# Sums over 16 ranks as trees of half-precision additions, and 16 instead of 20 blocks of U split with GpSimd's help

## The chip, the core and the metric

The kernel runs on one core of one Trainium2 chip. The metric is the device time of one execution in microseconds (us). Five engines run their own instruction streams and meet at semaphores: PE (TensorE, matrix products), DVE (VectorE), ACT (ScalarE), POOL (GpSimd) and SP, which here only issues loads.

## The reference

A two-layer decoder step over 288 tokens (256 of a new sequence, 32 of eight decoding sequences), width 1024. Layer 0 mixes with an S5 state space model, layer 1 with HGRN2; each is followed by a PEER mixer, a layer of 16384 one-neuron experts of which every token uses 8 heads x 16. The part that the change touches is PEER's routing:

```python
s1 = einsum('thd,nd->thn', q[..., :128], keys1)      # 128 scores per token and head
s2 = einsum('thd,nd->thn', q[..., 128:], keys2)
v1, i1 = top_k(s1, 16);  v2, i2 = top_k(s2, 16)
cand = v1[..., :, None] + v2[..., None, :]           # 256 candidates
sc, pos = top_k(cand, 16)
idx  = take_along_axis(i1 * 128 + i2 (as a 16x16 table), pos)
gate = softmax(sc)
out  = sum_k gelu(u_tab[idx] . x) * gate * v_tab[idx]
```

## The kernel before

**PEER as dense products.** For the 256 new tokens the kernel doesn't fetch rows. It streams all of U (128 blocks of 128x1024) and multiplies every block with x, then all of V. A weight block is split into a high and a low half-precision part, and a block takes three passes of eight products (`three_passes`, L290 to L292): 24 matmuls of 256 columns. Each layer therefore runs query projection (`wq`, 16 blocks), U (128 blocks), V (128 blocks) on PE.

**Two names for U.** U's first `UA` = 20 blocks are the segment `ua`, the other 108 the segment `ub` (`SEGMENTS`). For both, ACT makes the high parts in two halves (`split_hi`, L229). The low parts of `ua` are made by POOL, also in two halves (`split_lo`, L240; `BY_POOL`), for which ACT first scales the block (L221). Those of `ub` are made by DVE in one instruction (`split_lo_whole`, L249). After a block's products ACT applies Gelu from PSUM into `act3` (L1539).

**Routing, while `ua` runs.** DVE spends the time of `ua` on routing for the new tokens: the best 16 of each score list (`peer_topk_dve`), the 54 candidates (`peer_pairs_dve`, L1400 to L1405), and then the two indices of each of the 256 picks per token row. `peer_first_dve` and `peer_second_dve` (L1423 to L1443) compare each position with 16 starts, multiply the comparison with 16 steps, and add over the 16 ranks. There are three such sums: L1430 (`row_start`), L1438 and L1443 (`e12`), each one `tensor_reduce` of 128x4096 half-precision values to 128x256. `softmax_end` (L1453 to L1455) follows. All of this is one queue on DVE, in that order, nearly every instruction waiting for the one before it (`cnt.link`).

**The meeting point.** PE's queue holds: the blocks of `ua`, then six transposes (`peer_tr_pe`, L1515) that wait for the softmax (`pgt`), then the blocks of `ub`. DVE's queue holds: routing, softmax, then the low parts of the first two blocks of `ub`. So no block of `ub` begins before routing has ended. ACT makes the exponential for the softmax (L1500) among its Gelu blocks, at the first block of the last trip of `ua`; a trip is four blocks (`RING`).

**After it.** `ub` starts with `G0` = 3 trips during which DVE prepares gates and one-hot tables in the gaps (L1490 to L1495, L1694, L1704), up to block `GA` = UA + 4 G0 = 32. Blocks 32 to 127 run in bodies of 12 blocks with four groups of one-hot products (L1641), and DVE works through the routing of the 32 decoding tokens one part a body (`peer_sample_dve`, parts 0 to 6; parts 4 and 5 call `peer_first_dve` and `peer_second_dve` again, on 128x512 values).

Of the kernel before, what the change touches and what calls it, by code (L numbers as in the profile page):

```python
# [12 lines left out]
ALU = mybir.AluOpType  # L13
AX = mybir.AxisListType
# [19 lines left out]
PH, NK, TK = 8, 128, 16  # L34
# [13 lines left out]
UNSC = 1.0 / (SC * SC)  # L48


UA = 20
SEGMENTS = [("glu", 16), ("wq0", 16), ("ua0", UA), ("ub0", NK - UA), ("v0", NK), ("win", 32), ("wout", 8),
            ("wq1", 16), ("ua1", UA), ("ub1", NK - UA), ("v1", NK)]
FIRST, _n = {}, 0
# [49 lines left out]
def build(nc, t_in, t_out):  # L104
    with ExitStack() as ctx:
# [73 lines left out]
        def zbank(k, n=T):  # L179
            return ps[:, 4 + k, 0:n]  # L180
# [9 lines left out]
        def block_used(eng, name, i, k):  # L190

            eng.wait_ge(used, i * 2 * RING + 2 * (FIRST[name] + k + 1))
# [66 lines left out]
        def per_block(eng, name, split, post, a=0, b=None, ahead=0, following=()):  # L259


            trips = N_BLOCKS[name] // RING
            b = trips if b is None else b

            def body(i, first, last):
                for k in range(RING):
                    if split and not (last and k >= 2):
                        split(eng, name, i, k + 2)
                    elif split and k - 2 < len(following):
                        split(eng, following[k - 2], 0, k - 2)  # L270
                    post(i, k, first)
            if split and a == 0:
                for k in range(ahead, 2):
                    split(eng, name, 0, k)
            if a == 0:
                body(0, True, trips == 1)
                a = 1
            end = b - 1 if b == trips else b
            if a + 1 == end:
                body(a, False, False)  # L280
            elif a < end:
                with eng.Fori(a, end) as i:
                    body(i, False, False)
            if b == trips and a < b:
                body(trips - 1, False, True)
# [306 lines left out]
        def s5_root_act(act):  # L592
            act.wait_ge(s5_ss, 1)
            nc.scalar.activation(rstd4, ps[:, 0, 0:N4], ACT.Sqrt, bias=epsc[:, 0:1], scale=1.0 / D).then_inc(s5_std, 1)
# [556 lines left out]
        act3 = big[:, 0:TAIL].rearrange("p (j t) -> p j t", j=NK)  # L1151
        GROUPS = TP // GT
        UBT = (NK - UA) // RING
        G0 = 3
        GA = UA + G0 * RING
        TRIPS, PER = 3, 4
        BODIES = GROUPS // PER
        SPOTS = [0, 3, 6, 9]
        assert G0 + BODIES * TRIPS == UBT and PER * BODIES == GROUPS

# [38 lines left out]
        NS = 2 * NK  # L1199
        main = Ranks(UA * TP, 2 * PH)  # L1200
        samp = Ranks(TAIL + D, QH)
# [130 lines left out]
        def states_out(eng, L):  # L1332

            for o_ in ((out_s5,), (out_hgp, out_hgs))[L]:
                eng.wait_ge(o_, 16)
# [72 lines left out]
        def ranks(r, a):  # L1408
            return a.rearrange("p (n a) -> p n a", a=TK)

        def heads(r, a):
            return a.rearrange("p (h k a) -> p h k a", h=r.nh, k=TK)

        def ranks2(r, a):
            return a.rearrange("p n (a d) -> p n a d", d=2)

        def peer_first_dve(v, cnt, r):

            vv = nc.vector
            L_ = cnt.link  # L1420
            n, pair, byhead = r.n, [P, r.n, TK // 2, 2], [P, r.nh, TK, TK]
            pos = r.posu.rearrange("p h k -> p (h k)")
            L_(vv.tensor_copy(r.pos2, pos[:, :, None].to_broadcast([P, n, 2])))  # L1423
            L_(vv.tensor_tensor(ranks2(r, ranks(r, r.past)), r.pos2[:, :, None, :].to_broadcast(pair),
                                ranks2(r, starts[:, None, :].to_broadcast([P, n, TK])), ALU.is_ge))
            cnt.add(vv.tensor_tensor(ranks(r, r.picked[0]), ranks(r, r.past), steps[:, None, :].to_broadcast([P, n, TK]),
                                     ALU.mult))
            L_(vv.tensor_tensor(heads(r, r.picked[1]), heads(r, r.past), r.key_steps[:, :, None, :].to_broadcast(byhead),
                                ALU.mult))
            L_(vv.tensor_reduce(r.row_start, ranks(r, r.picked[0]), AX.X, ALU.add))  # L1430

        def peer_second_dve(v, cnt, r):

            vv = nc.vector
            L_ = cnt.link
            n, pair, byhead = r.n, [P, r.n, TK // 2, 2], [P, r.nh, TK, TK]
            cnt.add(vv.tensor_tensor(r.col2, r.pos2, r.row_start[:, :, None].to_broadcast([P, n, 2]), ALU.subtract))
            L_(vv.tensor_reduce(r.e12[:, 0], ranks(r, r.picked[1]), AX.X, ALU.add))  # L1438
            L_(vv.tensor_tensor(ranks2(r, ranks(r, r.here)), r.col2[:, :, None, :].to_broadcast(pair),
                                ranks2(r, iota_h[:, None, 0:TK].to_broadcast([P, n, TK])), ALU.is_equal))  # L1440
            L_(vv.tensor_tensor(heads(r, r.picked[2]), heads(r, r.here),
                                r.idh[:, 1, :, None, 2:TK + 2].to_broadcast(byhead), ALU.mult))
            L_(vv.tensor_reduce(r.e12[:, 1], ranks(r, r.picked[2]), AX.X, ALU.add))  # L1443

        def peer_softmax_dve(v, cnt, L):

# [51 lines left out]
        def peer_exp_act(act, L):  # L1498
            act.wait_ge(psh[L], 1)
            nc.scalar.activation(main.gate, main.gate, ACT.Exp).then_inc(pex[L], 1)  # L1500
# [5 lines left out]
        def peer_tr_pe(pe, L):  # L1506

            pe.wait_ge(pgt[L], 1)
            pe.wait_ge(pss[L], 2 * PH)
            pe.wait_ge(pst, 2 * L + 2)  # L1510
            gate = main.gate.rearrange("p h k -> p (h k)")
            for j in range(2):
                for m in range(3):
                    src = (main.e12[:, m] if m < 2 else gate)[:, j * P:(j + 1) * P]
                    nc.tensor.transpose(ps[:, m, j * P:(j + 1) * P], src, ident[:, :]).then_inc(ptr[L], 1)  # L1515

        def peer_u_pe(pe, L, part, a=0, b=None):

            if part == "ua":
                pe.wait_ge(pq[L], 32)  # L1520
            off = 0 if part == "ua" else UA

            def free(i, k, first):

                if not (first and part == "ua"):
                    pe.wait_ge(pge[L], i * 4 + (off + k - 3))
            project(pe, f"{part}{L}", free, None, a, b, n=TP)

        def peer_u_act(act, L, part, a=0, b=None, exp_at=None):

            if part == "ua":
                states_out(act, L)
            off = 0 if part == "ua" else UA

            def post(i, k, first):
                block_used(act, f"{part}{L}", i, k)
                if exp_at is not None and k == exp_at:
                    peer_exp_act(act, L)
                nc.scalar.activation(act3[:, ds(i * RING + (off + k), 1), :].rearrange("p o t -> p (o t)"), zbank(k, TP),  # L1539
                                     ACT.Gelu, scale=UNSC).then_inc(pge[L], 1)  # L1540
            per_block(act, f"{part}{L}", split_hi, post, a, b, ahead=2,
                      following=[f"ub{L}" if part == "ua" else f"v{L}"] * 2)
# [65 lines left out]
        def trip_of(d, kk):  # L1608
            return d * TRIPS + (G0 + kk // RING), kk % RING

# [344 lines left out]
        def hg_lb_act(act):  # L1955
            act.wait_ge(hg_lbm, 2)
            for k in (1, 2):
                nc.scalar.activation(lt[k], lt[k], ACT.Exp).then_inc(hg_lbe, 1)
# [461 lines left out]
        def _(pe):  # L2420
# [5 lines left out]
            for L in range(2):  # L2426
# [3 lines left out]
                peer_tr_pe(pe, L)  # L2430
                peer_u_pe(pe, L, "ub", 0, G0)
                peer_ug_pe(pe, L)
# [6 lines left out]
        @block.scalar  # L2439
        def _(act):  # L2440
            act.wait_ge(s_const, 10)
            s5_params_act(act)
            s5_early_act(act)
            s5_root_act(act)
            s5_diagonal_act(act)
            s5_prepare_act(act)
            s5_loop_act(act)
            glu_act(act)
            for L in range(2):
                norm_act(act, 2 * L + 1, f"wq{L}")  # L2450
                peer_query_act(act, L)
                peer_u_act(act, L, "ua", 0, 4)
                peer_u_act(act, L, "ua", 4, 5, exp_at=0)
                peer_u_act(act, L, "ub", 0, G0)
                peer_ug_act(act, L)
                peer_v_act(act, L)
                norm_act(act, 2 * L + 2, "win" if L == 0 else None)
                if L == 0:
                    hg_lb_act(act)
                    hg_act(act)  # L2460
# [113 lines left out]
```

## Time and profile before

| | us |
|---|---|
| runs shown: median (lowest to highest) of 3 | 2026.27 (2024.35 to 2026.5) |
| the profiled execution, its own time | 2027.03 |
| its span, first to last instruction | 2025.3 |
| PE busy | 1857.4 (92% of the span) |
| DVE busy | 1661.6 (82%) |
| ACT busy | 1244.7 (61%) |
| POOL busy | 428.9 (21%) |

The span of a profile is cut into instructions with a start, a length and, in brackets, the idle time of the engine in front of it and what ended it. Where rows are merged, "x2" is their number, and the length runs from the first start to the last end. Matmuls are pipelined: one is 0.27 us long, and the next starts about 0.11 us after it. The share of busy time is a mean over stages with different limits; the stage around the change is read by itself.

### The profile page before, as it was taken

To read this page: it belongs to the slowest core of one execution; us is meant where nothing else is said; L and a number is where in the kernel's file an instruction comes from. 1 tells how busy PE (TensorE), PEld (TensorE's weight loads), DVE (VectorE), ACT (ScalarE), POOL (GpSimd) and SP (SyncE) were. 2 spreads that over 40 slices of the span, in tenths; PEclk is the share of its full clock that TensorE was granted. 3 is DMA by queue.
4 is the path that set the end of the run, shared out by engine and by line. 5 is a ranking of instruction groups with operands and counts; after the bars stand their busy time and mean duration, and the time that the engine had idled before them with its cause. 6 is when DMAs were issued, how large, how long until landed. Compare 5 with 4: busy or idle time off the path is not lost. (4 is left out here: it accounts for less than half of the span.)

```text
span 2025.3 us, 51494 instructions
## 1 busy us (share of the span) xinstructions
PE 1857.4 (92%) x19196; PEld 1618.1 (80%) x19196; DVE 1661.6 (82%) x3232; ACT 1244.7 (61%) x2548; POOL 428.9 (21%) x383
## 2 busy tenths in 40 slices
PE   4359898999999999999999878989999999999997
PEld 4357677888889888888777756778888888888886
DVE  8895688788898788799777876887888988887996
ACT  7535786565655555655666657865666555555564
POOL 4410675000000122133100006760000001221330
PEclk9559999999999999999999689999999999999999
DMA  2014355555556788799755043455555567887994
GB/s 81 36 33 152 107 157 163 181 175 177 175 179 212 257 297 301 263 322 340 249 192 158 11 167 115 149 167 186 176 176 176 183 200 261 305 297 258 331 338 149
DMA packets 107624, 397.68 MB, mean 196 GB/s; under 512 B 12848, under 2 KB 12848, under 8 KB 106992
## 3 DMA queue, kind: packets, MB, share of 16 engines
q1 hardware_dynamic: 88560, 319.84, 46.9%
q0 software_dynamic: 18944, 76.33, 12.2%
q8 instruction: 66, 1.08, 0.2%
q14 instruction: 54, 0.44, 0.1%
HBM read 389.92 MB, written 6.19 MB: 196 GB/s over the span
## 5 line engine op out<-in xcount | busy, mean ns | idle before, releaser
L229 ACT ACTIVATE wsp<-ring 128x512 f16<-128x512 f32 x1200 | 751.1, 630 | 637.8 <-PE ps L292 615.7
L290 PE MATMUL ps<-hs,wsp 128*128 128x256 f16 (+1 forms) x2672 | 739.0, 277 | 28.8 <-POOL wsp L240 14.3
L291 PE MATMUL ps<-hs,wsp 128*128 128x256 f16 (+1 forms) x2672 | 738.9, 277 | 0.0
L292 PE MATMUL ps<-hs,wsp 128*128 128x256 f16 (+1 forms) x2672 | 738.9, 277 | 0.0
L290 PE MATMUL ps<-hT,wsp 128*128 128x256 f16 x2048 | 558.3, 273 | 6.3 <-DVE hT L1801 6.3
L291 PE MATMUL ps<-hT,wsp 128*128 128x256 f16 x2048 | 558.2, 273 | 0.0
L292 PE MATMUL ps<-hT,wsp 128*128 128x256 f16 x2048 | 558.2, 273 | 0.0
L242 DVE SCALAR_TENSOR_TENSOR wsp<-ring,wsp 128x512 f16<-128x512 f32 x624 | 416.8, 689 | 152.7 <-ACT wsp L229 150.7
L249 DVE SCALAR_TENSOR_TENSOR wsp<-ring,wsp 128x1024 f16<-128x1024 f32 x216 | 264.3, 1224 | 102.6 <-ACT wsp L229 98.2
L290 PEld LDWEIGHTS ps<-hs,wsp 128*128 128x128 f16 x2672 | 262.1, 98 | 74.4 <-POOL wsp L240 12.1
L292 PEld LDWEIGHTS ps<-hs,wsp 128*128 128x128 f16 x2672 | 262.1, 98 | 39.4
L291 PEld LDWEIGHTS ps<-hs,wsp 128*128 128x128 f16 x2672 | 262.1, 98 | 38.6
L1560 POOL DMA_INDIRECT big<-in_rows,small x64 | 73.7, 1152 | 890.3 <-DVE small L1482 531.8
L290 PEld LDWEIGHTS ps<-hT,wsp 128*128 128x128 f16 x2048 | 200.6, 98 | 30.0 <-DVE hT L1801 6.9
L292 PEld LDWEIGHTS ps<-hT,wsp 128*128 128x128 f16 x2048 | 200.4, 98 | 23.2
L291 PEld LDWEIGHTS ps<-hT,wsp 128*128 128x128 f16 x2048 | 200.4, 98 | 23.1
L240 POOL TENSOR_TENSOR wsp<-ring,wsp 128x512 f16<-128x512 f32 x144 | 184.0, 1296 | 125.5 <-ACT wsp L229 124.2
L1560 POOL DMA_INDIRECT big<-in_v,small x64 | 90.8, 1419 | 213.2 <-DVE big L1590 136.9
L1801 DVE TENSOR_TENSOR hT<-big,hT 128x256 f16<-128x256 f32 x256 | 107.2, 419 | 0.0
L1787 ACT ACTIVATE hT<-big 128x256 f16 (+1 forms) x256 | 102.1, 399 | 1.1 <-DVE big L1720 1.1
L1704 DVE TENSOR_TENSOR shared<-shared,hT 128x1024 f16<-128x1024 f16 x128 | 82.5, 685 | 0.0
L1590 DVE SCALAR_TENSOR_TENSOR big<-big,small 128x1024 f32<-128x1024 f32 x62 | 79.3, 1279 | 0.0
(323 smaller groups left out, 1956.6 us busy)
## 6 DMA issues: line engine op xcount, KB each, us to landing
ring<-in_v SPq DMA_DIRECT2D x256, 512.0 KB, 4.8
ring<-in_ub SPq DMA_DIRECT2D x216, 512.0 KB, 3.5
ring<-in_ua SPq DMA_DIRECT2D x40, 512.0 KB, 3.5
ring<-in_wq SPq DMA_DIRECT2D x32, 512.0 KB, 3.5
ring<-in_win SPq DMA_DIRECT2D x32, 512.0 KB, 3.5
ring<-in_glu SPq DMA_DIRECT2D x16, 512.0 KB, 3.7
big<-in_hgs POOLq DMA_DIRECT2D x1, 4096.0 KB, 14.0
ring<-in_wout SPq DMA_DIRECT2D x8, 512.0 KB, 3.6
```

The costliest lines, as they stand in the source:

```text
L229: nc.scalar.activation(wsp[:, k % 2, 0, cols], ring[:, k, cols], ACT.Copy, scale=scale).then_inc(hi_ready, 1)
L240: nc.gpsimd.tensor_tensor(lo, w, hi, ALU.subtract).then_inc(lo_pool, 1)
L242: nc.vector.scalar_tensor_tensor(out=lo, in0=w, scalar=SC, in1=hi, op0=ALU.mult, op1=ALU.subtract).then_inc(lo_dve, 1)
L249: nc.vector.scalar_tensor_tensor(out=wsp[:, k % 2, 1, :], in0=ring[:, k, :], scalar=SC, in1=wsp[:, k % 2, 0, :], op0=ALU.mult, op1=ALU.sub ...
L290: nc.tensor.matmul(out, w_hi, hi, start=start, stop=False, **kw)
L291: nc.tensor.matmul(out, w_hi, lo, start=False, stop=False, **kw)
L292: return nc.tensor.matmul(out, w_lo, hi, start=False, stop=stop, **kw)
L1560: nc.gpsimd.indirect_dma_start(rows[n % BUFS], None, table, bass.IndirectOffsetOnAxis(ap=idx[:, n % SLOTS:n % SLOTS + 1], axis=0)).then_in ...
L1590: ins = nc.vector.scalar_tensor_tensor(out=acc, in0=r, scalar=w, in1=acc, op0=ALU.mult, op1=ALU.add)
L1704: ins = vv.tensor_tensor(paired(hot2g[:, f]), paired(hot2), gates[:, q, f, :, None, :].to_broadcast(pair), ALU.mult)
L1787: nc.scalar.activation(asp[:, k % 2, 0, :], act_block(i, k), ACT.Copy).then_inc(pah[L], 1)
L1801: nc.vector.tensor_tensor(asp[:, k % 2, 1, :], act_block(i, k), asp[:, k % 2, 0, :], ALU.subtract).then_inc(pal[L], 1)
```

## The change

The three sums over 16 ranks, for the new tokens and for the decoding ones, are made by a new function instead of `tensor_reduce`: three half-precision additions in place, of 8, 4 and 2 ranks to as many others, and a fourth from the last two ranks into the fp32 result. Each waits for the one before. `UA` becomes 16 and `G0` becomes 4, so `GA` stays 32. The exponential stays at the first block of the last trip of `ua`, which is now block 12. Nothing else changes.

```diff
-UA = 20
+UA = 16
-        G0 = 3
+        G0 = 4
+        def sum_ranks(cnt, r, out, a):
+            w = TK
+            while w > 2:
+                w //= 2
+                cnt.link(nc.vector.tensor_tensor(ranks(r, a)[:, :, 0:w], ranks(r, a)[:, :, 0:w],
+                                                 ranks(r, a)[:, :, w:2 * w], ALU.add))
+            cnt.link(nc.vector.tensor_tensor(out[:, :, None], ranks(r, a)[:, :, 0:1], ranks(r, a)[:, :, 1:2], ALU.add))
-            L_(vv.tensor_reduce(r.row_start, ranks(r, r.picked[0]), AX.X, ALU.add))
+            sum_ranks(cnt, r, r.row_start, r.picked[0])
-            L_(vv.tensor_reduce(r.e12[:, 0], ranks(r, r.picked[1]), AX.X, ALU.add))
+            sum_ranks(cnt, r, r.e12[:, 0], r.picked[1])
-            L_(vv.tensor_reduce(r.e12[:, 1], ranks(r, r.picked[2]), AX.X, ALU.add))
+            sum_ranks(cnt, r, r.e12[:, 1], r.picked[2])
-                peer_u_act(act, L, "ua", 0, 4)
-                peer_u_act(act, L, "ua", 4, 5, exp_at=0)
+                peer_u_act(act, L, "ua", 0, 3)
+                peer_u_act(act, L, "ua", 3, 4, exp_at=0)
```

## Rows read from the trace of the kernel before

**Rows 1.** PE in order of time, layer 0, last matmul of `ua` to `ub`

```profile
339.67 0.42 PE L292 MATMUL ps<-hs,wsp 128*128 128x256 f16 x1
340.46 0.88 PE L1515 MATMUL ps<-ident,big 128*128 128x128 f32 x6 [0.37 <-DVE big L1455]
341.69 0.27 PE L290 MATMUL ps<-hs,wsp 128*128 128x256 f16 x1 [0.35 <-DVE wsp L249]
```

**Rows 2.** the same place in layer 1

```profile
1351.05 0.88 PE L1515 MATMUL ps<-ident,big 128*128 128x128 f32 x6 [0.54 <-DVE big L1455]
```

**Rows 3.** DVE in order of time, layer 0, end of the routing and first blocks of `ub`

```profile
307.53 1.40 DVE L1405 TENSOR_TENSOR big<-big 128x256 f32<-128x256 f32 x1
...
313.44 3.13 DVE L1426 TENSOR_TENSOR big<-big,steps 128x4096 f16<-128x4096 f16 x1
...
319.77 4.42 DVE L1430 TENSOR_REDUCE big<-big 128x256 f32<-128x4096 f16 x1
324.23 1.54 DVE L1437 TENSOR_TENSOR big<-big 128x512 f16<-128x512 f16 x1
325.69 4.41 DVE L1438 TENSOR_REDUCE big<-big 128x256 f32<-128x4096 f16 x1
330.13 2.29 DVE L1439 TENSOR_TENSOR big<-big,iota_h 128x4096 f16<-128x4096 f16 x1
332.46 2.29 DVE L1441 TENSOR_TENSOR big<-big 128x4096 f16<-128x4096 f16 x1
334.78 4.42 DVE L1443 TENSOR_REDUCE big<-big 128x256 f32<-128x4096 f16 x1
...
339.98 0.42 DVE L1455 TENSOR_TENSOR big<-big 128x256 f32<-128x256 f32 x1
...
353.09 1.23 DVE L249 SCALAR_TENSOR_TENSOR wsp<-ring,wsp 128x1024 f16<-128x1024 f32 x1 [0.79 <-ACT wsp L229]
355.71 1.23 DVE L249 SCALAR_TENSOR_TENSOR wsp<-ring,wsp 128x1024 f16<-128x1024 f32 x1 [0.79 <-ACT wsp L229]
```

**Rows 4.** DVE in order of time, layer 1, the one length that differs

```profile
1342.22 3.12 DVE L1441 TENSOR_TENSOR big<-big 128x4096 f16<-128x4096 f16 x1
```

**Rows 5.** POOL in order of time, layer 0, low halves of `ua` from block 11

```profile
304.86 2.28 POOL L240 TENSOR_TENSOR wsp<-ring,wsp 128x512 f16<-128x512 f32 x2 [0.33 <-ACT wsp L229]
307.50 2.46 POOL L240 TENSOR_TENSOR wsp<-ring,wsp 128x512 f16<-128x512 f32 x2 [0.35 <-ACT wsp L229]
310.10 4.33 POOL L240 TENSOR_TENSOR wsp<-ring,wsp 128x512 f16<-128x512 f32 x2
314.38 6.36 POOL L240 TENSOR_TENSOR wsp<-ring,wsp 128x512 f16<-128x512 f32 x2
317.55 5.43 POOL L240 TENSOR_TENSOR wsp<-ring,wsp 128x512 f16<-128x512 f32 x3
```

**Rows 6.** ACT in order of time, layer 0, Gelu of block 12, a table load

```profile
313.21 0.37 ACT L1539 ACTIVATE big<-ps 128x256 f32 x1
...
329.94 1.28 ACT L1539 ACT_TABLE_LOAD   x1
```

**Rows 7.** DVE in order of time, layer 0, decoding tokens, part 5 of the routing

```profile
565.70 0.22 DVE L1437 TENSOR_TENSOR big<-big 128x64 f16<-128x64 f16 x1
565.84 0.68 DVE L1438 TENSOR_REDUCE big<-big 128x32 f32<-128x512 f16 x1
566.55 0.43 DVE L1439 TENSOR_TENSOR big<-big,iota_h 128x512 f16<-128x512 f16 x1
```

**Rows 8.** PE's waits in total between 1500 and 1690 us (us, times, longest)

```profile
PE ps L290 <- DVE wsp L249: 3.0, 3, 1.2
```

**Rows 9.** busy time by stretch: PE, PEld, DVE, ACT, POOL, granted clock, DMA

```profile
333.00:337.00 4.00, 1.09 (x11) 1.00 (x12) 3.97 (x2) 2.33 (x6) 3.57 (x2) 1.00 0.15 60
337.00:340.50 3.50, 3.13 (x17) 1.96 (x14) 3.40 (x5) 1.00 (x2) 0.00 (x0) 0.51 0.44 150
...
1224.55:1227.97 3.42, 3.42 (x15) 1.88 (x16) 3.42 (x9) 3.42 (x8) 0.00 (x0) 0.50 0.49 153
```

## The prediction, made before the changed kernel ran

> **What bounds the kernel now.** I first read the busy shares: PE 92%, DVE 82%, so PE's queue sets the time except where PE waits. Nearly all the later waits are short; the stage that the change touches is the one where PE and DVE meet, so I read PE in order of time there. In layer 0 PE's last matmul of `ua` ends at 339.67 + 0.42 = 340.09, and it then waits 0.37 us for the end of the softmax (L1455) and 0.35 us more for the first low part (L249); the first block of `ub` starts at 341.69 [rows 1]. In layer 1 PE waits 0.54 us at the same place [rows 2]. So both chains arrive almost together: PE with 20 blocks, DVE with its routing. What ends last is DVE, by less than half a microsecond. Then DVE in order of time [rows 3]: from L1430 to L1443 every instruction starts when the one before has ended. This queue has no slack. In it the three sums last 4.4 us each, 13.25 together, of the 20.63 us from 319.77 to the softmax's end at 340.40.
>
> From there PE works at its own pace: DVE's L249 of `ub` come every 355.71 − 353.09 = 2.62 us, and DVE waits 0.79 us in front of each for ACT, which waits for PE [rows 3]. Whatever moves the first block of `ub` therefore moves the end of the kernel.
>
> **Part 1: four blocks go from the cover to the path.** The four blocks 16 to 19 used to run on PE while DVE routed. With `UA` = 16 PE reaches the transposes four blocks earlier and stands, and the four blocks come after the routing, in the stage of 2.62 us a block. That costs 4 x 2.62 = 10.48 us a layer, less whatever the routing ends earlier. DVE's four added L249 (1.23 us each) lie in the 2.62 us of a PE block: trip four of `G0` has no table work left, so they are hidden. ACT loses four scalings (L221) and POOL eight halves a layer; neither ends anything. The break-even is plain: routing must end 10.48 us earlier in each layer.
>
> **Part 2: the trees.** No half-precision addition of this shape is in the trace; the nearest rows are the half-precision products and comparisons. 128x4096 takes 2.29 us (L1439), 128x512 takes 0.43 us (L1439 of the decoding tokens) [rows 3, 7]. These give (2.29 − 0.43) / 3584 = 0.52 ns an element and 0.16 us fixed. A tree's steps write 2048, 1024, 512 and 256 elements: 1.22, 0.69, 0.43 and 0.42 us. The last has an fp32 result, so I take the 0.42 us of the fp32 L1455 with the same 256. Linked instructions start about 0.04 us after the end of the one before (330.13 + 2.29 to 332.46). A tree is 2.76 + 4 x 0.04 = 2.92 us. A `tensor_reduce` takes 4.44 to 4.46 us to the next start. Undisturbed, a tree gains 1.54 us. If the strided pieces ran at half that rate, as the fp32 L1455 does (0.42 us for 256 is 1.04 ns an element), a tree would be 2.29 + 1.22 + 0.69 + 0.42 + 0.16 = 4.78 us, 0.33 us more than the reduce; I take the former, since L1439 also reads broken patterns (two elements repeated) at 0.52 ns.
>
> **Part 3: POOL and DVE hold each other up.** L1426 takes 3.13 us, L1439 with the same shape takes 2.29 when POOL is idle; and POOL's halves, 1.14 us alone (304.86: two in 2.28), take about 3.2 us beside them (314.38: two in 6.36) [rows 3, 5]. They take turns, and DVE pays 0.85 us for each turn. Beside L1430, a reduce, the remaining halves ran at 1.1 us (three in 5.43, of which the first lasted 3.2) and the reduce kept its 4.42 us. So a reduce is not disturbed by POOL and a two-input instruction is. The Trainium skill, page SBUF — State Buffer, section Who interferes with whom, says that a Vector instruction with two SBUF inputs contends with GpSimd's reads and that `tensor_reduce` on trn2 never does; by that rule the trees are exposed where the reduces were not, and these rows agree.
>
> Is POOL still busy at the first tree? Up to block 11 (the row at 304.86) POOL has done 24 halves. From 307.50 there are 2 + 2 + 2 starts up to 317.55, so halves 31 and 32, block 15, are the last two of the three at 317.55: they run from 320.75 to 322.98 [rows 5]. With `UA` = 16 they are POOL's last work, and they fall on the first tree. Its first three additions each wait a turn: 1.22 + 0.69 + 0.43 + 3 x 0.85, then 0.42, with gaps 5.47 us, against 4.46 for the reduce: 1.01 us lost. After that DVE is alone: L1437, 1.46 us to the next start with a POOL half beside it, loses that turn, a gain of 0.85; the second and third trees gain 1.52 and 1.54. Layer 0: routing ends 0.85 + 1.52 + 1.54 − 1.01 = 2.90 us earlier. In layer 1 L1441 takes 3.12 instead of 2.29 us, with POOL beside it [rows 4]; that 0.83 goes too: 3.73 us. Together 6.63.
>
> **Part 4: the exponential.** It moves to block 12 in ACT's queue. It waits for L1405, which is done at 308.93 [rows 3], 4.3 us before ACT gets there (block 12's Gelu, 313.21). Its two table loads of 1.28 us [rows 6] delay block 15's high part, which POOL doesn't take before 320.75. No cost; with the cover gone it would be some 3 us (two loads and the exponential) on PE, which by part 1 stands for longer anyway.
>
> **Part 5: the clock.** POOL's last half, held by two additions, will end about 324.5; PE's half block takes 1.3 us after it, so PE stands from about 326 to the transposes at 337.5 (340.40 − 2.90), some 11 us. After 4 us in which PE was busy for only 1.09, the granted clock was 0.51 for 3.5 us; in layer 1 there is a stretch of 3.42 us at 0.50 that was full of work [rows 9]. 0.5 is the 1.2 GHz level. So the first blocks of `ub` will run at half speed: I take one stretch of 3.4 us with half of it lost, 1.7 us a layer; between 0 and 3.4.
>
> **Part 6: the decoding tokens.** A 128x512 sum takes 0.71 us to the next start (565.84 to 566.55) [rows 7]. A tree there is 256, 128, 64 and 32 elements: by 0.16 + 0.52 ns about 0.29, 0.23, 0.19 and 0.18, with gaps 1.05 us (the 64-element L1437 is 0.22). Loss 0.34 us, three a layer. PE waits for L249 in just these bodies, up to 1.2 us [rows 8], so I put all of it on the path: 1.0 us a layer; between 0 and 1.7, the steps at half the rate.
>
> **The sum**, on the profiled execution's 2027.03 us (0.76 over the median of the runs shown): 20.96 (blocks) − 6.63 (routing) + 3.4 (clock) + 2.0 (decoding tokens) = +19.7, 2046.7 us.
>
> **Bounds.** Lowest: no tree ever meets POOL, 3 x 1.54 + 0.85 = 5.5 and 6.3 us gained, no clock loss, no decoding loss: +9.2, 2036. Highest: trees at half the rate, the first one against POOL (3 x 0.33 + 2.55 − 0.85 = 2.7 and 1.9 us lost), clock 6.8, decoding 3.4: 20.96 + 4.6 + 6.8 + 3.4 = +35.8, 2063.
>
> **The rivals.**
> - *The first tree doesn't meet POOL* (POOL gets through before it, or the short additions slip in between). Then the routing gains 11.8 in all and the sum is +14.6, 2041.6 us. For: block 15 is only two halves. Against: the half before them ends 1 us after the tree starts, so both are still to come [rows 3, 5].
> - *The strided additions run at half the rate.* Routing loses 4.6 in all, decoding about 3: 20.96 + 4.6 + 3.4 + 3 = +32, 2059 us. For: the trace has no addition with rows of 8, 4 or 2 out of 16. Against: the comparisons with broken inner patterns. The Trainium skill, page Vector Engine (DVE) Microarchitecture Reference, section 5.1, asks only for 16-bit values, step 1 and more than one element in a row, which the first three additions meet; no run here shows it yet.
> - *Not slower: the lock goes away altogether.* If POOL, with less to do, were through with block 15 before L1405, DVE would save about 0.85 us (L1405 even 1.40 − 0.42) on five more instructions, L1405 to L1428, besides the 5.5 and 6.3 us: 9.8 and 10.6 us a layer, the price of the four blocks. With PE standing only shortly there is no clock loss: 20.96 − 20.4, and up to 2.0 for the decoding tokens, 2027.6 to 2029.6 us, and lower if PE's own waits for POOL in `ua` go too. It decides at 10.48 us a layer. Against: POOL is paced by ACT and PE up to block 11, at 304.86 [rows 5], and the change doesn't touch that.
>
> **Chances.** Forecast 0.74 (2040 to 2053 by itself), first tree undisturbed 0.13, half-speed additions 0.08, no lock 0.05. The range for 8 in 10 goes from below the undisturbed case to the lower part of the half-speed one: 2037.5 to 2056. A measurement of this kernel tells about 0.2% (4 us) from no change. Only the last rival reaches that: faster 0.02, same 0.03, slower 0.95.
>
> **What would show it.** Right: PE idle some 11 us in front of the transposes in each layer; L1455 about 337.5 in layer 0, the first `ub` matmul near 338.8, and a stretch of low clock after it; three additions of 1.2 to 2.1, 0.7 to 1.5 and 0.4 to 1.3 us; the block then numbered 20 about 8 us later than before. Wrong: a PE wait there of under 2 us, a 2048-element addition over 2.2 us with POOL idle, or a difference that comes from another stage than these two and the decoding parts.

## The result and the profile after

The changed kernel takes 2051.91 us (median of 4, 2050.38 to 2053.36), the kernel before 2025.31 us in the same series (median of 4, 2024.34 to 2026.5). The ratio is 1.0133, interval 1.0121 to 1.0146: slower by 26.6 us. The span grew from 2025.3 to 2050.2 us.

The first part of the page of the changed kernel, busy time of each engine:

```profile
PE 1864.7 (91%) x19196; PEld 1622.1 (79%) x19196; DVE 1669.7 (81%) x3276; ACT 1237.4 (60%) x2540; POOL 403.1 (20%) x367
```

PE has the same 19196 instructions. Of the 24.85 us of span it stands idle for 17.6 more and is busy for 7.3 more. DVE in order of time, layer 0, from the first sum to the softmax's end; "x3" is the three half-precision additions of one tree, L1424 its fourth. It answers to [rows 3]:

```profile
316.60 5.12 DVE L1422 TENSOR_TENSOR big<-big 128x2048 f16<-128x2048 f16 x3
321.76 1.48 DVE L1424 TENSOR_TENSOR big<-big 128x256 f32<-128x256 f16 x1
323.27 1.54 DVE L1446 TENSOR_TENSOR big<-big 128x512 f16<-128x512 f16 x1
324.73 2.59 DVE L1422 TENSOR_TENSOR big<-big 128x2048 f16<-128x2048 f16 x3
327.36 0.62 DVE L1424 TENSOR_TENSOR big<-big 128x256 f32<-128x256 f16 x1
328.01 2.29 DVE L1448 TENSOR_TENSOR big<-big,iota_h 128x4096 f16<-128x4096 f16 x1
330.33 2.29 DVE L1450 TENSOR_TENSOR big<-big 128x4096 f16<-128x4096 f16 x1
332.66 2.60 DVE L1422 TENSOR_TENSOR big<-big 128x2048 f16<-128x2048 f16 x3
335.30 0.62 DVE L1424 TENSOR_TENSOR big<-big 128x256 f32<-128x256 f16 x1
...
336.69 0.42 DVE L1464 TENSOR_TENSOR big<-big 128x256 f32<-128x256 f32 x1
```

The second and third tree take 3.28 us to the next start, where a reduce took 4.44. The first takes 6.67 (316.60 to 323.27). What holds it up stands in POOL in order of time, layer 0:

```profile
304.31 2.46 POOL L240 TENSOR_TENSOR wsp<-ring,wsp 128x512 f16<-128x512 f32 x2 [0.32 <-ACT wsp L229]
306.94 17.32 POOL L240 TENSOR_TENSOR wsp<-ring,wsp 128x512 f16<-128x512 f32 x8 [0.17 <-ACT wsp L229]
```

POOL's last eight halves, blocks 12 to 15, last until 324.26, over the whole first tree and into the L1446 behind it. Then PE in order of time at the transposes, layer 0, for [rows 1]:

```profile
337.17 1.54 PE L1524 MATMUL ps<-ident,big 128*128 128x128 f32 x6 [11.37 <-DVE big L1464]
```

PE stands 11.37 us for the softmax's end, and comes out of it slow. Busy time by stretch in the changed kernel (PE, PEld, DVE, ACT, POOL, then granted clock, DMA share, GB/s), for [rows 9]: the start of `ua`, the wait, the first blocks of `ub`, and the start of V, all in layer 0:

```profile
276.50:280.00 3.50, 3.50 (x19) 2.54 (x18) 3.33 (x20) 1.39 (x2) 3.50 (x4) 0.52 0.47 145
...
326.00:337.00 11.00, 0.00 (x0) 0.00 (x0) 10.62 (x12) 0.74 (x2) 0.00 (x0) 0.59 0.08 31
337.00:341.40 4.40, 4.23 (x20) 3.28 (x21) 2.98 (x4) 0.00 (x0) 0.00 (x0) 0.50 0.45 126
341.40:344.00 2.60, 2.60 (x25) 2.28 (x24) 0.46 (x1) 1.53 (x3) 0.00 (x0) 0.98 0.55 200
...
672.50:676.00 3.50, 3.11 (x15) 2.24 (x16) 1.87 (x4) 0.28 (x1) 0.00 (x0) 0.52 0.59 165
```

In these stretches half speed (a granted clock of 0.50 to 0.52, the 1.2 GHz level) stands in three places: at the start of `ua`, behind the wait, and at the start of V. Before's own stretches in layer 0, same columns, at the start of `ua` and of V; and at the start of `ua` in layer 1:

```profile
278.60:282.00 3.40, 3.40 (x33) 3.04 (x32) 3.25 (x20) 2.45 (x4) 3.40 (x4) 1.00 0.46 153
...
662.60:666.00 3.40, 2.97 (x28) 2.67 (x29) 2.60 (x6) 0.77 (x2) 0.00 (x0) 1.00 0.59 166
...
1289.50:1293.00 3.50, 3.50 (x19) 2.44 (x17) 3.33 (x21) 1.32 (x2) 3.50 (x4) 0.53 0.49 142
```

**Where the 24.85 us of span came from.** I read the start of a stage as the start of its first matmul, in PE in order of time, and compared the stretches between such starts:

| stretch | before, layer 0 / 1 | after, layer 0 / 1 | difference | forecast |
|---|---|---|---|---|
| start of the span to `ua` of layer 0 | 278.10 | 276.00 | −2.1 | 0 |
| `ua` to the transposes | 62.36 / 62.11 | 61.17 / 61.17 | −2.1 | −6.6 |
| transposes to `ub` | 1.23 / 1.23 | 1.33 / 1.33 | +0.2 | 0 |
| `ub` to block 32 | 31.43 / 31.44 | 43.41 / 43.29 | +23.8 | 20.96 + 3.4 |
| block 32 to the last one-hot products | 281.28 / 281.26 | 282.35 / 282.36 | +2.2 | +2.0 |
| first block of V | 2.63 / 2.63 | 4.15 / 4.10 | +3.0 | 0 |
| all else | | | −0.1 | 0 |

The sum is +24.9, where 19.7 was forecast. The largest terms are as forecast; the routing gave back 2.1 us instead of 6.6, and the start of V costs 3.0 that no step spoke of. The first row differs between executions of one kernel too (see part 5 below), so its −2.1 can't be put down to the change.

### The profile page after: what moved, and what is told of

Its sections match the earlier page's. It is cut to its first block and busy times, and to the rows that moved or that the text cites. A ratio compares the mean times of both kernels' runs of the same rounds, so it can differ in the third digit from the quotient of the medians.

```text
span 2050.2 us, 51496 instructions
## 1 busy us (share of the span) xinstructions
PE 1864.7 (91%) x19196; PEld 1622.1 (79%) x19196; DVE 1669.7 (81%) x3276; ACT 1237.4 (60%) x2540; POOL 403.1 (20%) x367
## 3 DMA queue, kind: packets, MB, share of 16 engines
q8 instruction: 66, 1.08, 0.2%
## 5 line engine op out<-in xcount | busy, mean ns | idle before, releaser
L249 DVE SCALAR_TENSOR_TENSOR wsp<-ring,wsp 128x1024 f16<-128x1024 f32 x224 | 274.0, 1224 | 117.3 <-ACT wsp L229 113.3
L240 POOL TENSOR_TENSOR wsp<-ring,wsp 128x512 f16<-128x512 f32 x128 | 163.9, 1296 | 121.7 <-ACT wsp L229 120.4
L1569 POOL DMA_INDIRECT big<-in_v,small x64 | 85.0, 1328 | 219.0 <-DVE big L1599 142.7
```

The lines of the kernel that those rows point to most:

```text
L240: nc.gpsimd.tensor_tensor(lo, w, hi, ALU.subtract).then_inc(lo_pool, 1)
L249: nc.vector.scalar_tensor_tensor(out=wsp[:, k % 2, 1, :], in0=ring[:, k, :], scalar=SC, in1=wsp[:, k % 2, 0, :], op0=ALU.mult, op1=ALU.sub ...
L1569: nc.gpsimd.indirect_dma_start(rows[n % BUFS], None, table, bass.IndirectOffsetOnAxis(ap=idx[:, n % SLOTS:n % SLOTS + 1], axis=0)).then_in ...
```

## The experiments

The theory: the four blocks are the loss, each at its full price; a tree is faster than a reduce only where POOL is idle, and beside POOL each of its additions pays a turn of 0.85 us; the rest is half speed behind PE's wait, and slower sums for the decoding tokens. The rival: the four blocks alone are the loss and the trees are a gain throughout, or the trees are slow by themselves.

**Trees, but 20 blocks.**

```diff
-UA = 16
+UA = 20
-        G0 = 4
+        G0 = 3
-                peer_u_act(act, L, "ua", 0, 3)
-                peer_u_act(act, L, "ua", 3, 4, exp_at=0)
+                peer_u_act(act, L, "ua", 0, 4)
+                peer_u_act(act, L, "ua", 4, 5, exp_at=0)
```

> The trees alone: UA stays 20, G0 3, the exponential at block 16. Theory (routing on DVE and the 20 blocks on PE end almost together, and a tree takes turns with POOL): POOL still has blocks to do beside every tree, so routing gains at most 1 us a layer or loses, PE's blocks wait longer for POOL, and the trees of the decoding tokens cost 1.1 us a layer: 2025 to 2033 us, a little slower. Rival (a tree is 1.5 us shorter than a reduce wherever it stands): routing ends 4.6 us earlier, PE's last block of ua then sets the start of ub, 2024 to 2026 us.

Measured: 2040.91 us (2040.38 to 2043.19), ratio 1.0076 [1.0060, 1.0093] on 2026.32. That is outside the range I gave, upwards. DVE, POOL and PE of this kernel in order of time, layer 0:

```profile
317.17 5.13 DVE L1422 TENSOR_TENSOR big<-big 128x2048 f16<-128x2048 f16 x3
322.33 1.47 DVE L1424 TENSOR_TENSOR big<-big 128x256 f32<-128x256 f16 x1
323.83 1.54 DVE L1446 TENSOR_TENSOR big<-big 128x512 f16<-128x512 f16 x1
325.29 5.25 DVE L1422 TENSOR_TENSOR big<-big 128x2048 f16<-128x2048 f16 x3
330.57 1.46 DVE L1424 TENSOR_TENSOR big<-big 128x256 f32<-128x256 f16 x1
332.07 3.14 DVE L1448 TENSOR_TENSOR big<-big,iota_h 128x4096 f16<-128x4096 f16 x1
335.24 3.13 DVE L1450 TENSOR_TENSOR big<-big 128x4096 f16<-128x4096 f16 x1
338.40 4.28 DVE L1422 TENSOR_TENSOR big<-big 128x2048 f16<-128x2048 f16 x3
...
307.49 33.98 POOL L240 TENSOR_TENSOR wsp<-ring,wsp 128x512 f16<-128x512 f32 x16 [0.17 <-ACT wsp L229]
...
344.59 0.87 PE L1524 MATMUL ps<-ident,big 128*128 128x128 f32 x6 [1.58 <-DVE big L1464]
```

Every two-input instruction from 317.17 until POOL's end at 341.47 takes turns with POOL, L1448 and L1450 too, whose counterparts (L1439, L1441) in layer 0 of before took 2.29 us each [rows 3]: 13 turns (the third tree has two). POOL in turn is held up, so its last low parts come later, and PE waits for the softmax by 1.58 us all the same. From the start of `ua` to the transposes it is 68.03 us in both layers, 5.7 and 5.9 more than before. So the trees cost in both directions, and do so without the four blocks: they are no gain here. The range I gave had POOL beside every tree, but routing losing little: a whole tree beside POOL loses 2.2 us against a reduce (6.67 against 4.46), and there are nearly three of them a layer. The first block of V takes 2.63 us in layer 0 of this kernel and 3.91 in layer 1, which adds 1.3 us.

**16 blocks, but reduces.** The kernel before with `UA` = 16, `G0` = 4 and the exponential at block 12.

```diff
-UA = 20
+UA = 16
-        G0 = 3
+        G0 = 4
-                peer_u_act(act, L, "ua", 0, 4)
-                peer_u_act(act, L, "ua", 4, 5, exp_at=0)
+                peer_u_act(act, L, "ua", 0, 3)
+                peer_u_act(act, L, "ua", 3, 4, exp_at=0)
```

> The moved blocks alone: UA 16, G0 4, the exponential at block 12, all sums with tensor_reduce as before. Theory: four blocks of 2.62 us and 1.4 us of low clock a layer come onto the path, routing gains 0 to 1.7 us in all because POOL is done earlier: +21 to +26, 2046 to 2052 us. Rival (the trees make the changed kernel slow, the blocks are covered): under 2030 us.

Measured: 2049.18 us (2048.31 to 2050.95), ratio 1.0114 [1.0097, 1.0131]. PE at the transposes, layer 0:

```profile
337.15 1.54 PE L1515 MATMUL ps<-ident,big 128*128 128x128 f32 x6 [12.92 <-DVE big L1455]
```

It carries nearly all of the loss. From `ua` to the transposes it takes 61.27 and 61.50 us, against 61.17 in both layers with trees. Its two layers start `ua` at different clocks. Stretches of this kernel at the start of `ua` in layer 0 and 1, and POOL's last eight halves in layer 1:

```profile
275.90:279.40 3.50, 3.50 (x18) 2.56 (x19) 3.33 (x20) 1.86 (x4) 3.39 (x4) 0.53 0.40 91
1298.90:1302.30 3.40, 3.40 (x33) 3.05 (x32) 3.24 (x20) 2.45 (x4) 3.40 (x4) 1.00 0.46 139
...
1327.80 15.47 POOL L240 TENSOR_TENSOR wsp<-ring,wsp 128x512 f16<-128x512 f32 x8 [0.35 <-ACT wsp L229]
```

The changed kernel starts `ua` slowly in both layers (0.52 and 0.53), so layer 0 is the like pair: at 16 blocks the trees gain 0.1 us of routing there (0.3 in layer 1, from unlike starts), and lose 1.1 a layer in the decoding tokens. The whole times (1.0114 and 1.0133) have intervals that overlap; the stretches tell it.

**Reduce in the first sum and for the decoding tokens.** The changed kernel; trees are left only where POOL is idle.

```diff
         def sum_ranks(cnt, r, out, a):
+            if r is samp or out is r.row_start:
+                cnt.link(nc.vector.tensor_reduce(out, ranks(r, a), AX.X, ALU.add))
+                return
```

> UA 16 with tensor_reduce in the first sum of the routing (row_start) and in all sums of the decoding tokens; trees only in the second and third sum for the new tokens. Theory (the first tree loses 2.2 us a layer in turns with POOL, and L1446 another 0.85 behind it): against the changed kernel 4.4 to 6 us less from the routing and 2.2 us less from the decoding tokens, 2043 to 2046 us. Rival (the routing ends late because PE and POOL start ua late at the low clock, not because of the turns): only the 2.2 us, 2049 to 2050 us.

Measured: 2046.07 us (2044.39 to 2046.74), ratio 1.0096 [1.0079, 1.0113], at the upper end of what I expected. DVE and POOL of this kernel, layer 0:

```profile
318.30 4.42 DVE L1420 TENSOR_REDUCE big<-big 128x256 f32<-128x4096 f16 x1
322.76 1.53 DVE L1449 TENSOR_TENSOR big<-big 128x512 f16<-128x512 f16 x1
324.21 2.60 DVE L1425 TENSOR_TENSOR big<-big 128x2048 f16<-128x2048 f16 x3
...
308.64 15.10 POOL L240 TENSOR_TENSOR wsp<-ring,wsp 128x512 f16<-128x512 f32 x8 [0.18 <-ACT wsp L229]
```

With the reduce back in the first place, POOL's eight halves take 15.10 us instead of 17.32 and DVE's first sum 4.46 instead of 6.67; `ua` to the transposes falls to 58.96 and 58.95, 2.2 us a layer, just the difference of the two sums. The first tree's loss is thus a loss of DVE to POOL, and it lay on the path. The 0.85 us behind it that I had also hoped for did not come: L1449 still takes 1.53 us, because POOL is busy until 323.74.

**The exponential alone.** The kernel before with the exponential at block 12, 20 blocks, reduces.

```diff
-                peer_u_act(act, L, "ua", 0, 4)
-                peer_u_act(act, L, "ua", 4, 5, exp_at=0)
+                peer_u_act(act, L, "ua", 0, 3)
+                peer_u_act(act, L, "ua", 3, 4, exp_at=0)
+                peer_u_act(act, L, "ua", 4, 5)
```

> The kernel before with one edit: the exponential is made at block 12 of ua instead of block 16. Theory (routing on DVE sets the start of ub): PE's wait of 3.1 us in front of block 18 goes, PE stands in front of the transposes instead, and the time stays within 2 us of before, 2023 to 2027. Rival (PE's blocks set it): 2 to 3 us a layer less, 2020 us.

Measured: 2026.23 us (2023.64 to 2030.0), ratio 1.0001 [0.9992, 1.0011]. Costing it at nothing was right, as far as 20 blocks show it.

**PE kept busy through the wait.** The changed kernel with 92 idle products, into a PSUM bank that nothing reads, in front of PE's wait for the softmax.

```diff
-            pe.wait_ge(pgt[L], 1)
...
+            for n in range(92):
+                nc.tensor.matmul(ps[:, 3, 0:TP], hs[:, 0, n % KC, 0:P], hs[:, 0, n % KC, 0:TP], start=True, stop=True)
+            pe.wait_ge(pgt[L], 1)
```

> The changed kernel with 92 extra matmuls of 256 columns in PE's queue in front of its wait for the softmax, into a bank that nobody reads then: PE works through most of its 11 us of waiting. Theory (the wait also costs the clock): the first blocks of ub run at 2.4 GHz, 1.4 us a layer less, 2049 us; the wait itself stays. Rival (the clock costs nothing there, or the extra matmuls delay the transposes): 2052 us or more.

Measured: 2048.78 us (2047.5 to 2049.22), ratio 1.0117 [1.0101, 1.0134]. Stretches of this kernel with the transposes and the first blocks of `ub`, layer 0:

```profile
336.00:340.00 4.00, 2.48 (x21) 1.82 (x19) 3.83 (x8) 0.00 (x0) 0.00 (x0) 1.00 0.00 0
...
341.00:345.00 4.00, 4.00 (x39) 3.59 (x38) 2.04 (x4) 2.16 (x4) 0.00 (x0) 1.00 0.79 258
```

The clock stays at its full level, and the 16 blocks up to block 32 take 41.92 us in both layers, which is 16 x 2.62, instead of 43.41 and 43.29. So the clock's part of this stage is 1.5 and 1.4 us, and the blocks' part is exactly the forecast one.

**POOL without reads.** Three kernels in which POOL writes zeros for the low parts of `ua` instead of making them, which leaves out the low part of these weights: the changed kernel, the kernel before, and trees with 20 blocks. In all three the loop of POOL over the trips of `ua` is also written out, which the diff below leaves out.

```diff
-                if name in BY_POOL:
+                if name in ("ua0", "ua1"):
+                    nc.gpsimd.memset(lo, 0.0).then_inc(lo_pool, 1)
+                elif name in BY_POOL:
```

> The changed kernel, but POOL fills the low parts of the ua blocks with zero instead of computing them: it writes and reads nothing. The products of these blocks lose their low weight part. Theory (DVE's two-input instructions and POOL's reads take turns): L1433 to L1437 take 2.3 us instead of 3.2, the first tree 3.3 instead of 6.7, routing ends some 8.4 us earlier a layer: 2051.9 - 17 = 2035 us (2033 to 2037). Rival (these instructions are slow for another reason, PE's or ACT's traffic): 2050 to 2052 us.

> The kernel before with the same edit: POOL writes zeros for the low parts of ua. Theory: routing ends 5 to 6 us earlier a layer, and PE's 20 blocks, which no longer wait for POOL, end then too: 2013 to 2017 us. Rival (no turns): 2026 us.

> The trees with UA 20, POOL writing zeros for the low parts of ua. Theory (the 14.6 us that the trees alone cost are turns): the trees gain 1.2 us each, PE's 20 blocks set the start of ub, and 2.2 us for the decoding tokens remain: 2013 to 2019 us, within 4 us of the reduces under the same edit. Rival (the trees cost by themselves): 2030 us or more.

| | whole time, us | `ua` to the transposes, layer 0 / 1 | the same with POOL's reads |
|---|---|---|---|
| changed kernel | 2033.01 (2030.05 to 2034.3) | 52.14 / 52.16 | 61.17 / 61.17 |
| kernel before | 2012.07 (2010.84 to 2015.3) | 55.60 / 55.95 | 62.36 / 62.11 |
| trees, 20 blocks | 2011.64 (2009.12 to 2012.95) | 53.74 / 53.75 | 68.03 / 68.03 |

The changed kernel came out in its range, the other two slightly below theirs. DVE and POOL of the third kernel, layer 0:

```profile
313.30 2.62 DVE L1424 TENSOR_TENSOR big<-big 128x2048 f16<-128x2048 f16 x3
...
316.62 0.69 DVE L1448 TENSOR_TENSOR big<-big 128x512 f16<-128x512 f16 x1
...
314.46 1.19 POOL L240 MEMSET wsp<- 128x512 f16 x2 [1.43 <-ACT wsp L229]
```

The turns are gone, although POOL writes as many tiles as before: the first tree's three additions take 2.62 us with two memsets beside them, 5.13 beside subtractions. POOL is also less busy, 0.52 us for a memset against 1.16 for a subtraction alone. Without the turns trees with 20 blocks are level with reduces (2011.64 and 2012.07), with them they are 14.6 us behind: this is what the contention costs, give or take the 2 us by which the starts of V differ among these kernels. `ua` starts at a granted clock of 1.00 in both layers of all three; the two layers of 16 blocks with reduces, 61.27 and 61.50 us, show how little of the third column's difference that can explain. The Trainium skill, page SBUF — State Buffer, section Who interferes with whom, says that a two-input Vector instruction contends with a GpSimd instruction that reads SBUF and not with one that only writes it. These runs agree, 1.54 us for the 128x512 instruction behind the first sum (here L1448) beside POOL's subtractions, 0.69 beside its memsets.

**POOL in smaller pieces.** The kernel before with the exponential at block 12, each low half of `ua` in two instructions of 256 elements. It was also the attempt at a version that beats both.

```diff
-                if name in BY_POOL:
+                if name in ("ua0", "ua1"):
+                    m = HALF // 2
+                    nc.gpsimd.tensor_tensor(lo[:, 0:m], w[:, 0:m], hi[:, 0:m], ALU.subtract)
+                    nc.gpsimd.tensor_tensor(lo[:, m:], w[:, m:], hi[:, m:], ALU.subtract).then_inc(lo_pool, 1)
+                elif name in BY_POOL:
```

> The kernel before (20 blocks, reduces) with the exponential at block 12 and with POOL making each low half of ua in two instructions of 256 elements instead of one of 512. Theory: a turn lasts as long as POOL's instruction, so a DVE two-input instruction beside POOL is held up by some 0.4 us instead of 0.85 (L1426, L1439 and L1441 take about 2.7 us instead of 3.13), and routing ends 2 to 4 us a layer earlier; but POOL gets half as much done in each of its turns, so PE's own wait for the last low parts of ua grows by as much, and the time stays between 2020 and 2032 us. Rival: the price of a turn is fixed (L1426 still 3.13 us), POOL's four quarters of a block take four turns, ua ends 5 us or more later in each layer, and the time is 2035 us or more.

Measured: 2036.72 us (2033.63 to 2037.58), ratio 1.0057 [1.0040, 1.0074]. DVE, POOL and PE of this kernel, layer 0:

```profile
310.55 2.64 DVE L1430 TENSOR_TENSOR big<-big,steps 128x4096 f16<-128x4096 f16 x1
...
311.00 2.71 POOL L242 TENSOR_TENSOR wsp<-ring,wsp 128x256 f16<-128x256 f32 x1
...
331.52 0.39 PE L294 MATMUL ps<-hs,wsp 128*128 128x256 f16 x1 [3.77 <-POOL wsp L242]
```

The price of a turn follows the theory: 2.64 − 2.29 = 0.35 us instead of 0.85. The time is that of the rival's range, by another way than the rival's: POOL gets one piece through for each DVE instruction (2.71 us for 256 elements, 3.20 for 512), so little more than half as much, and PE waits 3.77 us for it and runs at half speed behind that. `ua` to the transposes grows to 67.93 us in both layers. I had seen this loss and put it too low.

**Both kernels again, for a second trace.**

> The changed kernel, unchanged, for a second trace. Open: whether the stretch of low granted clock at the start of V (first block of V 4.1 instead of 2.6 us, in both layers) and the one at the start of ua in layer 0 belong to the kernel or to the single execution. If to the kernel: first V block 4.1 us in both layers again, ua slow again in layer 0 at about the same place, POOL in its last eight halves when the first tree begins. If to the execution: at least one of these is gone, and the span is 1.5 to 5 us shorter. By either theory the routing (start of ua to the transposes) is 61 us, within 1, in both layers, and the five additions beside POOL take their turns again.

> The kernel before, unchanged, for a second trace. If the low clock at the start of V belongs to the kernel, its first V block is 2.63 us in both layers again and the granted clock there 1.00; if it belongs to the execution, one of the two layers may show 4.1 us or more. By either theory the span is 2023 to 2030 us.

Measured: 2052.11 and 2028.31 us, one execution each; spans 2050.4 and 2026.6. The changed kernel, stretches at the start of V in layer 0 and 1:

```profile
672.80:676.30 3.50, 3.13 (x15) 2.19 (x16) 1.85 (x4) 0.30 (x1) 0.00 (x0) 0.51 0.59 173
1696.80:1700.30 3.50, 3.07 (x15) 2.21 (x16) 1.91 (x5) 0.23 (x1) 0.00 (x0) 0.51 0.61 169
```

The kernel before, at the start of `ua` in layer 0 and of V in layer 0 and 1:

```profile
279.80:283.30 3.50, 3.50 (x35) 3.14 (x33) 3.33 (x21) 2.54 (x4) 3.50 (x4) 1.00 0.48 139
664.00:667.40 3.40, 3.14 (x29) 2.83 (x30) 2.43 (x5) 0.94 (x2) 0.00 (x0) 1.00 0.58 163
1674.90:1678.30 3.40, 3.40 (x32) 3.04 (x33) 2.16 (x4) 1.21 (x3) 0.00 (x0) 1.00 0.70 181
```

Both patterns came again: the first block of V takes 4.12 and 4.09 us in the changed kernel, 2.63 twice in the one before, and of these two kernels `ua` of layer 0 starts slowly only in the changed one. So they come back from one execution of a kernel to the next, at least in these two traces of each. They don't go with the change alone, though: the kernel with only the exponential moved starts `ua` of layer 0 slowly too (0.54 from 279.00 to 282.50), the reduces with 16 blocks start it slowly in one layer and not in the other, and the trees with 20 blocks start V slowly in layer 1 alone.

## Why the prediction was right in direction and short by 5 us

**The bound and part 1, the four blocks: right.** 2.62 us each, 10.48 a layer; with the clock kept they are 41.92 us for 16 blocks, and the reduces with 16 blocks carry nearly the whole loss alone. PE's wait of 11.37 us was forecast as 11.

**Part 2, the trees' own time: nearly right.** The three additions together take 2.59 us; my 1.22, 0.69 and 0.43 with two gaps are 2.42. The last, into fp32, takes 0.62, not 0.42. An undisturbed tree is therefore 3.28 us and gains 1.16, not 1.54. The rival that the strided additions run at half the rate (4.78 us) is false. The Trainium skill, page Vector Engine (DVE) Microarchitecture Reference, section 5.1, asks for 16-bit values, step 1 and rows of more than one element for the double rate; the three additions meet it and their 2.59 us agree.

**Part 3, the first tree against POOL: the mechanism was right, its size wrong. This is the step that failed.** I counted two halves of POOL left at the first tree, hence three turns. There were four left besides the one under way, hence five turns: four in the tree (6.67 − 3.28 = 3.39 us, 0.85 each) and one in L1446 (1.54 instead of 0.69), which I had counted as freed. So the first tree lost 2.21 us instead of 1.01, L1446 gained nothing instead of 0.85, and the other two gained 1.16 and 1.17 instead of 1.52 and 1.54. In layer 0 that is +0.12 us from the first sum to the softmax's end, and so it is there (20.63 to 20.51); in layer 1, with the 0.83 of L1441, which went as forecast, 0.94 (21.45 to 20.51). The forecast was 2.90 and 3.73.

Why was the count wrong? I took it in layer 0 of before and used it for both. POOL and DVE in order of time, layer 1 of the kernel before, show what I had not read:

```profile
1319.87 28.72 POOL L240 TENSOR_TENSOR wsp<-ring,wsp 128x512 f16<-128x512 f32 x16 [0.17 <-ACT wsp L229]
...
1329.54 4.42 DVE L1430 TENSOR_REDUCE big<-big 128x256 f32<-128x4096 f16 x1
```

There POOL begins block 12 at 1319.87, 30.93 us after the start of `ua` (1288.94), and DVE its first sum 40.60 after it. In layer 0 of before it is 29.40 (307.50 from [rows 5], less 278.10) and 41.67. Both layers of the changed kernel have 30.94 and 30.93, and 40.60. So before's layer 0 was the exception of the four, with POOL 1.5 us ahead and DVE 1.1 us behind. It is also the only one in which the granted clock at the start of `ua` is 1.00; in the others it is 0.52 to 0.53. The other traces bear this out. Nine of them leave POOL's halves as they are, which makes 18 such stages: in three `ua` starts at 1.00 (layer 0 of before in both traces, layer 1 of the reduces with 16 blocks), with block 12 at 29.40 or 29.41 and the first sum at 41.67 or 41.68; in the other 15 it starts at half speed, with block 12 at 30.93 or 30.94 and the first sum at 40.59 to 40.61. In layer 1 of the reduces with 16 blocks POOL ends 3.20 us after the first sum begins (1327.80 + 15.47, less 1340.07), just as my count had it. So POOL's phase goes with the clock at the start of `ua`; no run sets that clock on purpose, and what decides it is open. It also gives the rest of layer 0's stretch: 1.1 us less in front of the first sum.

That the softmax of layer 0 ends at 337.11, near the 337.5 that I had named, is luck: `ua` began 2.1 us earlier and the first sum came 1.1 us sooner after it, against 2.8 us that the sums did not gain.

**Part 4, the exponential: right**, 1.0001.

**Part 5, the clock: right behind the wait** (1.49 and 1.37 a layer against 1.7), and missing where no step looked. The start of V costs 1.5 us a layer more, a difference from another stage, which I had named as a sign of being wrong. PE's waits of the changed kernel between 500 and 690 us (in total, times, longest), for which [rows 8] has only the decoding part of layer 1:

```profile
PE ps L290 <- DVE wsp L249: 4.0, 3, 1.8
PE ps L290 <- DVE hT L1810: 3.2, 1, 3.2
```

The wait in front of V is 3.2 us in both kernels, and yet the clock falls behind it only in the changed one. What makes the difference is open: the start of V was slow with 16 blocks and reduces too (4.3 us in layer 0), and with 20 blocks and quarters (4.02), in one layer of the trees with 20 blocks (3.91), but not in the kernel with only the exponential moved (2.63). On the other side the kernel before spends 2.1 us more in front of `ua` of layer 0, where its clock is 0.80 between 216 and 220 us and the changed kernel's is 1.00. Its second trace spends 1.3 us more still (`ua` from 279.36), and over all traces `ua` of layer 0 starts between 275.6 and 279.4.

**Part 6, the decoding tokens: right.** DVE of the changed kernel, part 5 of the routing, for [rows 7]:

```profile
574.97 0.79 DVE L1422 TENSOR_TENSOR big<-big 128x256 f16<-128x256 f16 x3
575.80 0.22 DVE L1424 TENSOR_TENSOR big<-big 128x32 f32<-128x32 f16 x1
576.05 0.42 DVE L1448 TENSOR_TENSOR big<-big,iota_h 128x512 f16<-128x512 f16 x1
```

A tree is 1.08 us to the next start, 0.37 more than the reduce; three are 1.1, and the stage grew by 1.07 and 1.10: all of it was on the path. In layer 1 PE's wait for L249 went from 3.0 to 4.0.

**The rivals.** That the first tree goes undisturbed is false. That the lock goes away altogether is false for this kernel, but its price was well worked out: with POOL's reads taken away routing is shorter than before by 10.2 and 10.0 us, where that rival had 9.8 and 10.6. Its time was not: that kernel takes 2033.01 us, not 2027.6 to 2029.6, because PE too reaches the transposes sooner, stands there for 8.72 us and starts both `ub` and V slowly (first blocks of 3.80 and 3.99 us in layer 0). The changed kernel's time lies in the range, but not for the range's reason: its upper part was there for additions at half the rate, and was filled by the turns and the start of V instead.

**The sum.** The error of +5.2 us on the span is made of +4.5 (routing), +3.0 (V), +0.2 (the decoding tokens), −0.3 (clock behind the wait, with the transposes), −2.1 (the start) and −0.1 (all else).

## What to carry to other kernels

Replace a reduce by a tree of two-input additions only where GpSimd doesn't read SBUF at the same time: alone the tree took 3.28 us against 4.44, beside GpSimd 6.67. For the decoding tokens' short sums it lost even alone, 1.08 us against 0.71. Shortening one side of a meeting point by less than what is taken from its cover makes the kernel slower by the difference, so compare the two in microseconds first (here 10.48 us a layer against 1.2 and 0.9). Where a loop runs once per layer, read the phase of its engines in every layer; one of two was the exception here.

## What the runs showed of the hardware beyond what I had expected

- A turn between POOL and DVE costs DVE a part of POOL's piece (0.85 us of 1.16 for 512 elements, 0.35 of 0.66 for 256), and costs POOL nearly a whole DVE instruction (3.20 us and 2.71 us a piece beside instructions of 2.29 us): here the engine with the shorter instructions lost more. Smaller pieces on POOL made the kernel 0.6% slower.
- A half-precision addition of 256 elements into fp32 takes 0.62 us, the fp32 product of the same size 0.42.
- The granted clock fell to 0.51 behind a wait of 3.2 us in one kernel and stayed at 1.00 behind an equal wait in another, in two traces of each; with trees and 20 blocks it did either, in the two layers of one trace. Why is open.
- A start of `ua` at half speed instead of full puts POOL's block 12 later by 1.5 us and DVE's first sum earlier by 1.1, in 18 stages of nine traces.
